# Decoder attention stage: where a sample's turned probabilities lie, and the order of scores, products, block transpositions and copies

## The chip, the cores and the metric

The kernel runs on one core of a Trainium2 chip. The metric is the device time of one execution in microseconds (us). The core has TensorE (matrix products), VectorE, ScalarE, GpSimd and SyncE; each works through its own queue in order, and they meet through semaphores. TensorE's results go to PSUM, here eight banks of 512 float32 columns for each of 128 partitions.

## The reference

One inference step of a two-layer decoder, for a prompt of 256 tokens and for 8 samples of one new token each. The first layer mixes by convolution, the second by latent attention; each is followed by a mixture of 32 experts and a gated term. Of the second layer's attention this matters:

- For the prompt, 16 heads: scores of 256 by 256 with a causal mask, a softmax by rows, and the product with the values.
- For each sample, the cached rows of 2048 past tokens (a latent of 256 numbers and a rotary key of 32) are picked by a page table. Scores of 16 heads against all of them, a softmax, and the weighted sum of the latents:

```
s_past = einsum('shc,tc->hst', ql, cp) + einsum('shr,tr->hst', qp, kp)
prob = softmax(concatenate([s_past, s_new]) * SCALE)
o_lat = einsum('hst,tc->shc', prob[..., :n_past], cp) + ...
```

## The kernel before, in words

The program is a sequence of blocks; each engine has its own list of instructions in each. The change is in the block of `attention` (line 2685), which is followed by `outputs_stage` (line 2944) with its own block and by the second mixture of experts. `outputs_stage` handles the last sample's softmax and product itself; the change does not touch it, nor `probs_turned` (line 2924), which it still calls.

In `attention` one turn of the loop over b handles sample b and two prompt heads, h = 2b and 2b + 1, so there are eight turns.

**A sample.** Its 128 times 16 cached rows, 128 partitions by 16 KB of latents and 2 KB of keys (2.36 MB in all), are gathered from memory by two indirect DMAs that GpSimd issues (`load_cache`, line 2675) into one of two rooms in SBUF, by b modulo 2. The gather for sample b waits until the output product of sample b - 2 has left that room (line 2719). VectorE turns the rows in 32 by 32 blocks in five parts (`blocks_turned`, line 2802): four of the latents, one of the keys; the first part waits for the gather. The five parts have one room, which all samples share. TensorE forms the scores in five groups, one for each part (`sample_scores`, line 2754), into banks 4 to 7. VectorE takes their maximum (`sample_max`, line 2828), ScalarE the exponential (`sample_exp`, line 2875, through `by_rows`). TensorE turns the 64 by 1024 probabilities in eight transposes into bank 4 (`sample_turn`, line 2768), ScalarE copies them to SBUF (`sample_turned`, line 2881), TensorE multiplies them with the latents into bank 1, columns 0 to 255 (`sample_out`, line 2772), and ScalarE copies that out (`sample_copy`, line 2885).

**A prompt head.** TensorE forms scores in bank 2 or 3 (`head_scores`), VectorE adds the mask and takes the row maxima (`head_mask`, line 2811), ScalarE the exponentials and row sums (`head_exp`), VectorE the reciprocals (`head_invert`, line 2824), ScalarE multiplies by them (`head_divide`, line 2862), TensorE turns the result in three transposes (`head_turn`, line 2736), ScalarE copies it out (`head_turned`), and TensorE forms the product of both heads with the values in bank 0, columns 0 to 255 (`heads_out`, line 2743), which ScalarE copies out (`heads_copy`, line 2889).

The order on each engine is written out by hand. In turn b of the loop:

- TensorE (lines 2780 to 2795): turn and output product of sample b - 1; scores of sample b, groups 0 and 1; first head turn; group 2; second head turn; groups 3 and 4; the heads' product; scores of the next two heads.
- VectorE (lines 2835 to 2847): both masks; first part transposed; first reciprocal; second part; second reciprocal; parts 3 to 5; the sample's maximum.
- ScalarE (lines 2893 to 2907): exponential of head h; the copy of the turned probabilities of sample b - 1; exponential of head h + 1; both divisions; the output copy of sample b - 1; the copies of both turned heads; the exponential of sample b; the heads' output copy.

Of the kernel before, what the change touches and what calls it, by code (L numbers as in the profile page):

```python
# [24 lines left out]
P = 128  # L25
D = 1024
DC = D // P
SEQ = 256
# [264 lines left out]
def col(s, name, rows=slice(None)):  # L293
    a, n = CONST[name]
    return s.const[rows, a:a + n]
# [2389 lines left out]
def attention(nc, s, io, QT, KT, V, ccT, qlat, qpe, caches, idx, top, total, ob, oT, probs, sc, q_room, sample):  # L2685
# [11 lines left out]
    with ExitStack() as ctx:  # L2697
# [16 lines left out]
        with nc.Block() as block:  # L2714
# [11 lines left out]
            @block.tensor  # L2726
            def _(pe):
                def head_scores(h):
                    if h >= 2:
                        pe.wait_ge(s.head_pt.sem, s.head_pt.at(h - 1))  # L2730
                    for i, (a, n) in enumerate(tiles):
                        last = pe.matmul(s.ps[:, 2 + h % 2, a:a + n], QT[:, h, i * P:(i + 1) * P], KT[:, h, 0:n],
                                         start=True, stop=True)
                    last.then_inc(s.head_qk.sem, 1)

                def head_turn(h):
                    pe.wait_ge(s.head_p.sem, s.head_p.at(h + 1))
                    for k in range(3):
                        last = pe.transpose(s.ps[:, 2 + h % 2, k * P:(k + 1) * P], pr[:, h % 2, k * P:(k + 1) * P],
                                            col(s, "ident"))  # L2740
                    last.then_inc(s.head_turned.sem, 1)

                def heads_out(b):
                    pe.wait_ge(s.head_pt.sem, s.head_pt.at(2 * b + 2))
                    if b >= 1:
                        pe.wait_ge(s.head_oe.sem, s.head_oe.at(b))
                    for i, (at, first, rows) in enumerate(((0, 0, SEQ), (P, SEQ, P))):
                        for a in range(2):
                            h, r = 2 * b + a, VH * a
                            last = pe.matmul(s.ps[r:r + VH, 0, at:SEQ], V[i][:, h * VH:(h + 1) * VH],  # L2750
                                             pT[:, a, first:first + rows], start=(i == 0), stop=(i == 1))
                    last.then_inc(s.head_o.sem, 1)

                def sample_scores(b, n):
                    pe.wait_ge(s.att_blocks.sem, s.att_blocks.at(parts * b + n + 1))
                    for a in range(blocksT[n].shape[2]):
                        d = 2 * n + a
                        first = (BLOCKS * b + d) * H
                        for c in range(2):
                            for g in range(PER):  # L2760
                                rows = slice(32 * g, 32 * g + 32)
                                last = pe.matmul(s.ps[32 * c:32 * c + 32, 4 + g, 0:SEQ], q_room[rows, first:first + 32],  # L2762
                                                 blocksT[n][rows, 8 * c:8 * c + 8, a, :],
                                                 start=(d == 0), stop=(d == BLOCKS - 1))
                    if n == parts - 1:
                        last.then_inc(s.att_qk.sem, 1)

                def sample_turn(b):
                    pe.wait_ge(s.att_exp.sem, s.att_exp.at(b + 1))
                    probs_turned(pe, s, spr).then_inc(s.att_turned.sem, 1)  # L2770

                def sample_out(b):
                    pe.wait_ge(s.att_pt.sem, s.att_pt.at(b + 1))
                    if b >= 1:
                        pe.wait_ge(s.att_oe.sem, s.att_oe.at(b))
                    sample_product(pe, s, spT, caches[b % 2][0]).then_inc(s.att_o.sem, 1)

                head_scores(0)
                head_scores(1)
                for b in range(NB):  # L2780
                    h = 2 * b
                    if b >= 1:
                        sample_turn(b - 1)
                        sample_out(b - 1)
                    sample_scores(b, 0)
                    sample_scores(b, 1)
                    head_turn(h)
                    sample_scores(b, 2)
                    head_turn(h + 1)
                    sample_scores(b, 3)  # L2790
                    sample_scores(b, 4)
                    heads_out(b)
                    if b < NB - 1:
                        head_scores(h + 2)
                        head_scores(h + 3)

            @block.vector
            def _(dve):
                link = chained(dve, s.dve)
                V_ = nc.vector  # L2800

                def blocks_turned(b, n):
                    if n == 0:
                        dve.wait_ge(s.cache_in[b % 2].sem, s.cache_in[b % 2].at(32 * (b // 2 + 1)))
                        if b >= 1:
                            dve.wait_ge(s.att_qk.sem, s.att_qk.at(b))
                    c, r = caches[b % 2]
                    src = c[:, :, 64 * n:64 * n + 64] if n < pairs else r[:, :, :]
                    V_.transpose(blocksT[n].rearrange("p j a r -> p j (a r)"), src).then_inc(s.att_blocks.sem, 1)  # L2809

                def head_mask(h):
                    dve.wait_ge(s.head_qk.sem, s.head_qk.at(h + 1))
                    if h >= 2:
                        dve.wait_ge(s.head_exp.sem, s.head_exp.at(h - 1))
                    V_.scalar_tensor_tensor(out=sc[h % 2][:, :], in0=s.ps[:, 2 + h % 2, 0:3 * P], scalar=SCALE,
                                            in1=col(s, "mask"), op0=ALU.mult, op1=ALU.add)\
                        .then_inc(s.head_s.sem, 1)
                    dve.wait_ge(s.head_s.sem, s.head_s.at(h + 1))
                    V_.tensor_reduce(mx[:, h % 2, 0:1], sc[h % 2][:, 0:P], AX.X, ALU.max)
                    link(V_.tensor_reduce(mx[:, h % 2, 1:2], sc[h % 2][:, P:3 * P], AX.X, ALU.max))  # L2820
                    V_.tensor_scalar(mx[:, h % 2, :], mx[:, h % 2, :], -1.0, None, ALU.mult)\
                        .then_inc(s.head_max.sem, 1)

                def head_invert(h):
                    dve.wait_ge(s.head_exp.sem, s.head_exp.at(h + 1))
                    V_.reciprocal(sm[:, h % 2, :], sm[:, h % 2, :]).then_inc(s.inverted.sem, 1)

                def sample_max(b):
                    dve.wait_ge(s.att_qk.sem, s.att_qk.at(b + 1))
                    link(V_.tensor_reduce(top[0:64, b:b + 1], s.ps[0:64, 4:8, 0:SEQ], AX.XY, ALU.max))  # L2830
                    V_.tensor_scalar(bias[0:64, b:b + 1], top[0:64, b:b + 1], -SCALE, None, ALU.mult)\
                        .then_inc(s.att_max.sem, 1)

                V_.memset(total[64:P, :], 0.0)
                for b in range(NB):
                    h = 2 * b
                    head_mask(h)
                    head_mask(h + 1)
                    blocks_turned(b, 0)
                    head_invert(h)  # L2840
                    blocks_turned(b, 1)
                    head_invert(h + 1)
                    blocks_turned(b, 2)
                    blocks_turned(b, 3)
                    blocks_turned(b, 4)
                    if b < NB - 1:
                        sample_max(b)
                s.n_link = link.made[0]

            @block.scalar  # L2850
            def _(act):
# [28 lines left out]

                def sample_turned(b):
                    act.wait_ge(s.att_turned.sem, s.att_turned.at(b + 1))
                    nc.scalar.copy(spT[:].rearrange("p i r -> p (i r)"), s.ps[:, 4, :]).then_inc(s.att_pt.sem, 1)

                def sample_copy(b):
                    act.wait_ge(s.att_o.sem, s.att_o.at(b + 1))
# [5 lines left out]

                for b in range(NB):
                    h = 2 * b
                    head_exp(h)
                    if b >= 1:
                        sample_turned(b - 1)
                    head_exp(h + 1)
                    head_divide(h)
                    head_divide(h + 1)  # L2900
                    if b >= 1:
                        sample_copy(b - 1)
                    head_turned(h)
                    head_turned(h + 1)
                    if b < NB - 1:
                        sample_exp(b)
                    heads_copy(b)

        for c in (s.head_qk, s.head_s, s.head_max, s.head_exp, s.inverted, s.head_p, s.head_turned, s.head_pt):
            c.ended(H)  # L2910
# [334 lines left out]
```

## Time and profile before

| | us |
|---|---|
| median of 3 runs | 1401.82 |
| lowest and highest run | 1390.42, 1402.33 |
| the profiled execution | 1389.52 |
| its span, first to last instruction | 1387.8 |
| attention stage in it, first head scores to the heads' last product | 724.7 to 829.7 |
| TensorE, VectorE, ScalarE busy over the span | 1137.4, 512.3, 319.5 |

A row of a timeline gives the start in us from the span's start, the duration, the engine, the line, the operation, output and input tiles with their shapes, how many instructions were merged, and in brackets the engine's idle time before with what ended it. PE is TensorE, PEld its weight loads, DVE VectorE, ACT ScalarE, POOL GpSimd, SP SyncE. A matrix product in float32 shows as two instructions, so one score group is x32 and two are x64. `cacheT` and `uT` hold the transposed parts, `s_probs` and `s_probsT` the probabilities of a sample and the turned ones. A granted clock of 1.00 is 2.4 GHz, 0.50 is 1.2 GHz.

### The profile page before, as it was taken

The page shows a single profiled execution, that of the slowest core. Times are in us where ns is not written, and L with a number is a line of the kernel's source. Part 1 is how long each engine was busy: PE and PEld are TensorE (multiplying, and loading weights), DVE is VectorE, ACT ScalarE, POOL GpSimd, SP SyncE. Part 2 cuts the span into 40 slices and gives each one's busy share as a digit, 9 for nine tenths or more (in the row PEclk, how much of TensorE's full clock was granted, in tenths as well). Part 3 has the DMA queues.
Part 4 walks back from the last instruction along what each step waited for, and adds up shares of the span by engine and source line. Part 5 has one row for each costly group of instructions (what it writes and reads, how often), then busy time and mean ns, then how long its engine had stood idle before and what let it go on. Part 6 is the DMA issues. An engine that isn't in the chain of part 4 may idle for free. (4 is left out here: it accounts for less than half of the span.)

```text
span 1387.8 us, 26628 instructions
## 1 busy us (share of the span) xinstructions
PE 1137.4 (82%) x11489; PEld 706.3 (51%) x11489; DVE 512.3 (37%) x1383; ACT 319.5 (23%) x809; POOL 57.8 (4%) x84
## 2 busy tenths in 40 slices
PE   8999998857859676799988889998957859667687
PEld 7766664524425333368764457654524425333355
DVE  3883523212213122155756762622212212112145
ACT  4564321100101101133214540321100101101133
POOL 0110000000000000001011100000000000000000
PEclk9999999978979888899978999999988969878999
DMA  9545499999999999998024448599999999999990
GB/s 328 175 183 217 177 402 426 427 426 425 428 427 426 427 427 425 423 359 285 1 90 170 162 148 339 218 378 425 427 427 426 427 426 427 426 426 425 425 341 32
DMA packets 61681, 464.20 MB, mean 334 GB/s; under 512 B 17789, under 2 KB 29082, under 8 KB 34655
## 3 DMA queue, kind: packets, MB, share of 16 engines
q1 hardware_dynamic: 52414, 338.10, 59.7%
q0 software_dynamic: 8992, 123.74, 21.5%
q8 instruction: 95, 1.56, 0.5%
q10 hardware_dynamic: 144, 0.52, 0.1%
q14 instruction: 36, 0.29, 0.1%
HBM read 460.80 MB, written 2.49 MB: 334 GB/s over the span
## 5 line engine op out<-in xcount | busy, mean ns | idle before, releaser
L1040 PE MATMUL ps<-area,uT 128*32 128x256 f32 x2560 | 180.4, 442 | 89.7 <-DMA area<-in_w_exp_up_dram 86.4
L1040 PE MATMUL ps<-area,xsT 128*32 128x256 f32 x2048 | 147.6, 452 | 89.6 <-DMA area<-in_w_exp_up_dram 89.6
L1913 DVE TENSOR_TENSOR hidden<-silu,ps 128x128 f32<-128x128 f32 x72 | 20.7, 288 | 480.4 <-ACT silu L1766 480.4
L1040 PEld LDWEIGHTS ps<-area,uT 128*32 128x32 f32 x2560 | 90.8, 126 | 175.2 <-DMA area<-in_w_exp_up_dram 95.9
L1052 PE MATMUL ps<-area,hiddenT 128*32 128x256 f32 x2304 | 149.0, 401 | 20.2 <-issue 14.6
L1040 PEld LDWEIGHTS ps<-area,xsT 128*32 128x32 f32 x2048 | 75.0, 129 | 160.2 <-DMA area<-in_w_exp_up_dram 98.3
L1818 DVE COPY y<-ps 32x256 f32<-32x256 f32 x140 | 58.3, 416 | 181.7 <-PE ps L1052 179.9
L1392 PE MATMUL ps<-sel,u_rows 128*128 128x256 f32 (+3 forms) x480 | 124.3, 385 | 0.0
L1766 ACT ACTIVATE silu<-ps 128x128 f32<-128x128 f32 x72 | 20.0, 278 | 452.0 <-PE ps L1040 451.9
L1052 PEld LDWEIGHTS ps<-area,hiddenT 128*32 128x32 f32 x2304 | 71.7, 114 | 86.5 <-issue 34.0
L1392 PEld LDWEIGHTS ps<-sel,u_rows 128*128 128x128 f32 (+1 forms) x480 | 77.5, 188 | 44.7 <-issue 37.2
L1750 ACT COPY y<-ps 32x256 f32<-32x256 f32 x140 | 51.2, 366 | 155.2 <-PE ps L1052 154.3
L1596 PE MATMUL ps<-share,y 128*128 128x264 f32 (+1 forms) x288 | 83.9, 413 | 1.8 <-DVE hT L1801 1.5
L1596 PEld LDWEIGHTS ps<-share,y 128*128 128x128 f32 (+1 forms) x288 | 48.3, 189 | 37.2 <-issue 26.6
L1007 POOL DMA_DIRECT2D area<-in_w_exp_down_dram x50 | 26.7, 534 | 842.7 <-issue 643.9
L2081 PE MATMUL ps<-uT,area 128*128 128x264 f32 x256 | 58.6, 387 | 0.0
L1801 DVE TENSOR_TENSOR hT<-ps,hT 128x264 f32<-128x264 f32 x144 | 53.6, 409 | 5.0 <-PE ps L1596 4.9
L2081 PEld LDWEIGHTS ps<-uT,area 128*128 128x128 f32 x256 | 48.1, 190 | 8.7 <-DMA area<-in_w_ple_gate_dram 0.3
L2809 DVE STREAM_TRANSPOSE cacheT<-area 128x1024 f32<-128x1024 f32 x32 | 38.0, 1222 | 2.1 <-DMA area<-in_cache_kpe_dram,cache_rows 2.1
L2762 PE MATMUL ps<-cacheT,uT 32*32 32x256 f32 x1024 | 36.4, 409 | 2.7 <-DVE cacheT L2809 2.7
L592 PE MATMUL ps<-uT,area 128*128 128x264 f32 x160 | 36.6, 388 | 0.9 <-DVE conv_acc_sb L775 0.9
L592 PEld LDWEIGHTS ps<-uT,area 128*128 128x128 f32 x160 | 30.1, 190 | 6.7 <-DVE conv_acc_sb L775 1.3
(420 smaller groups left out, 1285.7 us busy)
## 6 DMA issues: line engine op xcount, KB each, us to landing
area<-in_w_exp_gate_dram SPq DMA_DIRECT2D x62, 2048.0 KB, 27.3
area<-in_w_exp_up_dram SPq DMA_DIRECT2D x62, 2048.0 KB, 33.8
area<-in_w_exp_down_dram POOLq DMA_DIRECT2D x50, 2048.0 KB, 15.3
area<-in_w_exp_down_dram SPq DMA_DIRECT2D x12, 2048.0 KB, 21.5
area<-in_conv_w_in_dram SPq DMA_DIRECT2D x8, 1024.0 KB, 21.9
area<-in_w_ple_gate_dram SPq DMA_DIRECT2D x8, 1024.0 KB, 17.5
area<-in_conv_w_out_dram SPq DMA_DIRECT2D x1, 4096.0 KB, 26.1
area<-in_w_exp_gate_dram SPq DMA_DIRECT2D x4, 1024.0 KB, 22.2
```

The lines of the kernel that those rows point to most:

```text
L592: done = pe.matmul(s.ps[:, pair(m) + half, 0:T], w_in[:, k, a:a + P], s.uT[:, k, :], start=(k == 0), stop=(k == DC - 1))
L1007: engine.dma_start(down_view(s, slot).rearrange("p j d -> p (j d)"), src.rearrange("a p n -> (a p) n"))\
L1040: last = pe.matmul(s.ps[SLOT * j:SLOT * (j + 1), bank, 0:2 * P].rearrange("p (a f) -> p a f", a=2), xT[:, k, :], up[:, :, k, j * P:(j + 1) ...
L1052: last = pe.matmul(s.ps[SLOT * g:SLOT * (g + 1), bank, 0:q], hidden[:, SLOT * j:SLOT * (j + 1)], down[:, j, g * q:(g + 1) * q], start=(j = ...
L1392: last = pe.matmul(s.ps[:, bank, (c % 2) * WIDE + at:(c % 2 + 1) * WIDE], rows_of(m, t, c), m.sel[0:rows, t, at:WIDE], start=(t == 0), sto ...
L1596: pe.matmul(s.ps[:, 6 + c % 2, 0:T], y[0:rows, quad % 2, c * P:(c + 1) * P], share[0:rows, 0, :], start=True, stop=True).then_inc(s.comb_m ...
L1750: last = nc.scalar.copy(y[a:a + SLOT, (e // PER) % 2, g * q4:(g + 1) * q4], s.ps[SLOT * g:SLOT * (g + 1), 3 + e % 2, 0:q4])
L1801: V.tensor_tensor(s.hT[:, c, :], s.ps[:, 6 + c % 2, 0:T], s.hT[:, c, :], ALU.add)\
L1818: last = V.tensor_copy(y[a:a + SLOT, (e // PER) % 2, g * q4:(g + 1) * q4], s.ps[SLOT * g:SLOT * (g + 1), 3 + e % 2, 0:q4])
L2081: mm = pe.matmul(s.ps[:, banks[c], 0:T], w[:, k, c * P:(c + 1) * P], s.uT[:, k, :], start=(n == 0), stop=(n == DC - 1))
L2762: last = pe.matmul(s.ps[32 * c:32 * c + 32, 4 + g, 0:SEQ], q_room[rows, first:first + 32], blocksT[n][rows, 8 * c:8 * c + 8, a, :], start= ...
L2809: V_.transpose(blocksT[n].rearrange("p j a r -> p j (a r)"), src).then_inc(s.att_blocks.sem, 1)
```

## The change

The turned probabilities of a sample no longer go to bank 4, but in four transposes each to columns 256 to 511 of banks 0 and 1; the turn waits for the heads' output copy (which reads bank 0) and for the previous sample's output copy (which reads bank 1). ScalarE's copy reads both halves. TensorE forms the first score group of sample b between the turn and the output product of sample b - 1. VectorE transposes the first part of a sample ahead of both masks, and the second part ahead of the first reciprocal. On ScalarE the copy of the turned probabilities goes ahead of the first head's exponential, the sample's output copy ahead of the divisions, and the heads' output copy ahead of the sample's exponential.

```diff
--- before.py
+++ after.py
@@ -2767,7 +2767,14 @@
 
                 def sample_turn(b):
                     pe.wait_ge(s.att_exp.sem, s.att_exp.at(b + 1))
-                    probs_turned(pe, s, spr).then_inc(s.att_turned.sem, 1)
+                    pe.wait_ge(s.head_oe.sem, s.head_oe.at(b + 1))
+                    if b >= 1:
+                        pe.wait_ge(s.att_oe.sem, s.att_oe.at(b))
+                    for j in range(8):
+                        a = SEQ + 64 * (j % 4)
+                        last = pe.transpose(s.ps[:, j // 4, a:a + 64], spr[:, j * P:(j + 1) * P],
+                                            col(s, "ident", slice(0, 64))[:, 0:64])
+                    last.then_inc(s.att_turned.sem, 1)
 
                 def sample_out(b):
                     pe.wait_ge(s.att_pt.sem, s.att_pt.at(b + 1))
@@ -2781,8 +2788,9 @@
                     h = 2 * b
                     if b >= 1:
                         sample_turn(b - 1)
+                    sample_scores(b, 0)
+                    if b >= 1:
                         sample_out(b - 1)
-                    sample_scores(b, 0)
                     sample_scores(b, 1)
                     head_turn(h)
                     sample_scores(b, 2)
@@ -2834,11 +2842,11 @@
                 V_.memset(total[64:P, :], 0.0)
                 for b in range(NB):
                     h = 2 * b
+                    blocks_turned(b, 0)
                     head_mask(h)
                     head_mask(h + 1)
-                    blocks_turned(b, 0)
+                    blocks_turned(b, 1)
                     head_invert(h)
-                    blocks_turned(b, 1)
                     head_invert(h + 1)
                     blocks_turned(b, 2)
                     blocks_turned(b, 3)
@@ -2880,7 +2888,7 @@
 
                 def sample_turned(b):
                     act.wait_ge(s.att_turned.sem, s.att_turned.at(b + 1))
-                    nc.scalar.copy(spT[:].rearrange("p i r -> p (i r)"), s.ps[:, 4, :]).then_inc(s.att_pt.sem, 1)
+                    nc.scalar.copy(spT[:].rearrange("p (a i) r -> p a (i r)", a=2), s.ps[:, 0:2, SEQ:2 * SEQ]).then_inc(s.att_pt.sem, 1)
 
                 def sample_copy(b):
                     act.wait_ge(s.att_o.sem, s.att_o.at(b + 1))
@@ -2892,19 +2900,19 @@
 
                 for b in range(NB):
                     h = 2 * b
-                    head_exp(h)
                     if b >= 1:
                         sample_turned(b - 1)
+                    head_exp(h)
                     head_exp(h + 1)
+                    if b >= 1:
+                        sample_copy(b - 1)
                     head_divide(h)
                     head_divide(h + 1)
-                    if b >= 1:
-                        sample_copy(b - 1)
                     head_turned(h)
                     head_turned(h + 1)
+                    heads_copy(b)
                     if b < NB - 1:
                         sample_exp(b)
-                    heads_copy(b)
 
         for c in (s.head_qk, s.head_s, s.head_max, s.head_exp, s.inverted, s.head_p, s.head_turned, s.head_pt):
             c.ended(H)
```

## Rows read from the trace of the kernel before

**Rows 1.** Waits of the attention stage: who waited for whom, us in total, times, longest.
```profile
POOL area L2680 <- PE ps L2939: 71.9, 6, 17.1
...
DVE cacheT L2809 <- DMA area<-in_cache_kpe_dram,cache_rows: 2.1, 4, 0.7
```

**Rows 2.** Timeline, sample 1: start us, us, engine, line, operation, tiles, shapes, idle before.
```profile
740.53 0.70 PE L2927 MATMUL ps<-const,s_probs 64*128 64x64 f32 x8 [0.49 <-ACT s_probs L2919]
...
741.75 0.56 ACT L2883 COPY s_probsT<-ps 128x512 f32<-128x512 f32 x1
...
742.37 1.93 PE L2939 MATMUL ps<-area,s_probsT 128*32 128x256 f32 x32 [1.14 <-ACT s_probsT L2883]
...
744.23 1.96 PE L2762 MATMUL ps<-cacheT,uT 32*32 32x256 f32 x64
...
744.57 0.80 ACT L2865 ACTIVATE area<-area,row_sum 128x128 f32<-128x128 f32 x2 [0.39 <-DVE row_sum L2826]
...
745.28 0.35 ACT L2887 COPY area<-ps 128x256 f32<-128x256 f32 x1
...
749.73 1.22 DVE L2830 TENSOR_REDUCE s_max<-ps 64x1 f32<-64x1024 f32 x1 [2.33 <-PE ps L2762]
...
751.16 1.11 ACT L2919 ACTIVATE s_probs<-ps,s_bias 64x1024 f32<-64x1024 f32 x1 [2.48 <-DVE s_bias L2831]
751.31 0.56 DVE L2815 SCALAR_TENSOR_TENSOR area<-ps,const 128x384 f32<-128x384 f32 x1 [0.19 <-PE ps L2732]
```

**Rows 3.** Timeline of GpSimd: gathers that waited for a product (first and last).
```profile
744.61 0.94 POOL L2680 DMA_INDIRECT area<-in_cache_latent_dram,cache_rows  x1 [17.10 <-PE ps L2939]
745.85 0.95 POOL L2680 DMA_INDIRECT area<-in_cache_kpe_dram,cache_rows  x1 [0.31 <-issue]
...
810.32 0.94 POOL L2680 DMA_INDIRECT area<-in_cache_latent_dram,cache_rows  x1 [11.30 <-PE ps L2939]
```

**Rows 4.** Timeline of VectorE: first transpositions of samples 0, 2, 7; two maxima.
```profile
728.98 1.24 DVE L2809 STREAM_TRANSPOSE cacheT<-area 128x1024 f32<-128x1024 f32 x1
...
754.48 1.25 DVE L2809 STREAM_TRANSPOSE cacheT<-area 128x1024 f32<-128x1024 f32 x1 [0.45 <-DMA area<-in_cache_kpe_dram,cache_rows]
...
776.74 1.22 DVE L2830 TENSOR_REDUCE s_max<-ps 64x1 f32<-64x1024 f32 x1 [3.58 <-PE ps L2762]
...
788.63 1.22 DVE L2830 TENSOR_REDUCE s_max<-ps 64x1 f32<-64x1024 f32 x1 [2.33 <-PE ps L2762]
...
820.38 1.25 DVE L2809 STREAM_TRANSPOSE cacheT<-area 128x1024 f32<-128x1024 f32 x1 [0.64 <-DMA area<-in_cache_kpe_dram,cache_rows]
```

**Rows 5.** Line 2680, the gather's issue: time from issue to landing, 16 issues.
```profile
DMA to landing us min/median/max: 7.8/8.3/8.9
```

**Rows 6.** Timeline of TensorE: scores of sample 0, products, end of the stage.
```profile
730.27 3.67 PE L2762 MATMUL ps<-cacheT,uT 32*32 32x256 f32 x64 [2.67 <-DVE cacheT L2809]
...
754.26 2.82 PE L2939 MATMUL ps<-area,s_probsT 128*32 128x256 f32 x32 [1.14 <-ACT s_probsT L2883]
...
819.96 3.61 PE L2939 MATMUL ps<-area,s_probsT 128*32 128x256 f32 x32 [1.14 <-ACT s_probsT L2883]
...
825.39 0.55 PE L2739 MATMUL ps<-const,area 128*128 128x128 f32 x3
...
828.82 0.87 PE L2750 MATMUL ps<-area 128*64 128x256 f32 x8
```

**Rows 7.** Stretches: us, busy PE, PEld, DVE, ACT, POOL, granted clock, DMA share, GB/s.
```profile
741.00:754.00 13.00, 10.50 (x210) 6.24 (x208) 10.24 (x21) 7.74 (x24) 1.89 (x2) 1.00 0.48 184
...
733.00:734.00 1.00, 1.00 (x25) 0.19 (x10) 1.00 (x2) 0.00 (x0) 0.00 (x0) 0.50 0.29 115
...
821.00:822.00 1.00, 1.00 (x16) 0.42 (x11) 1.00 (x3) 0.29 (x1) 0.00 (x0) 0.50 0.00 0
```

**Rows 8.** Timeline of SyncE after the attention stage: weights of the next stage.
```profile
830.37 0.85 SPq L1007 DMA_DIRECT2D area<-in_w_exp_down_dram  x2
...
849.86 0.33 SPq L1001 DMA_DIRECT2D area<-in_w_exp_gate_dram  x1
```

## The prediction

> **What bounds the kernel now.** I read the waits of the attention stage first. Two of them belong together: GpSimd, which starts each sample's gather of cached rows, waits for the output product of the sample two before (line 2939), and VectorE's block transposition (line 2809) waits four times for a gather to land, by 0.7 us at most [rows 1]. So the gather is already as long as the work that hides it. The timeline of a sample shows the other circle [rows 2]: scores of sample b end, VectorE takes their maximum (749.73), ScalarE the exponential (751.16), TensorE turns the probabilities, ScalarE copies them out of bank 4, TensorE forms the output product, and only then the next scores begin, since they overwrite bank 4. In the sample at 740.53 TensorE has nothing from the end of the turn (741.23) to the product (742.37): 1.14 us.
>
> The GpSimd timeline gives the gather's start [rows 3], the VectorE timeline the start of the first transposition, which is the landing where it waited [rows 4]: 744.61 to 754.48 is 9.87 us, 810.32 to 820.38 is 10.06 us (first and last of the four; the other two are 10.10 and 9.78). I take **9.95 us** from gather start to landing. The smaller part of the pair starts 1.24 us after the first [rows 3]; over all sixteen issues 7.8 to 8.9 us pass from issue to landing [rows 5], so the eight gathers land 9.0 to 10.1 us from their start. Between samples 2 and 7 the first transpositions stand (820.38 - 754.48) / 5 = **13.18 us** apart.
>
> The time after the stage does not absorb a change of its length: SyncE starts the next stage's first expert weights when the attention block is left (830.37) and the streams of gate and up weights from 849.86 on [rows 8], behind TensorE's work of that stage. What the attention gains or loses I pass on one to one.
>
> **The change part by part.** Removed is the tie between scores and copy: the turned probabilities go to columns 256 to 511 of banks 0 and 1, so the first of five score groups can run between the turn and the product. TensorE's gap of 1.14 us is then filled. Eight transposes in each turn and one copy of 512 columns remain as they are (0.70 and 0.56 us [rows 2]); I give the two-bank copy the same price; were it that of two such copies, the 0.56 more would lie in the idle ahead of the first scores that is worked out below. The turn now also waits for two copies. That of the previous sample's output is done some 5 us before (745.28, against an exponential at 751.16 ahead of the next turn). That of the heads' output is moved ahead of the sample's exponential on ScalarE: 0.35 us for a copy of that size [rows 2], behind a heads' product of 0.87 us [rows 6] and while VectorE is at the maximum (1.22 us). Free as long as both together don't outlast the maximum; without that cover 0.35 us a sample. ScalarE's copy of the sample's output moves ahead of the divisions (0.35 us again); behind it wait the divisions (0.80 us each), and behind those the head turns. That one is not free, and I count it in the last term below.
>
> What is added is a wait. In VectorE's queue the first transposition of a sample moves ahead of both masks. Before, the masks (751.31 to 754.48 less 0.45 of waiting, 2.72 us [rows 2, 4]) ran while the gather was still landing. Now VectorE stands at the gather with both masks behind it, and behind the masks ScalarE's exponentials and TensorE's head turns. On TensorE the product of sample b-1 is moved behind the first scores of sample b, which need that transposition. And the product of b-1 is what releases the gather of b+1 on GpSimd's queue. So a circle closes once per sample that before took two samples to close:
>
> gather start to landing 9.95 [rows 3, 4]; first transposition to first score matmul 1.29 (728.98 to 730.27 [rows 4, 6]); first score group; product; and 0.31 to the next gather (744.30 to 744.61 [rows 2, 3]).
>
> The last two prices depend on TensorE's granted clock, and rows show both levels. At 2.4 GHz two score groups take 1.96 us, so one 0.98, and the product 1.93 [rows 2, 7]: circle 14.46. At 1.2 GHz two groups take 3.67, so one 1.84, and the product 3.61 [rows 6, 7]: circle 17.00. Which holds? TensorE now idles between the turn and the landing. From landing to the first head turn I work out 6.0 us below at full clock, 7.9 at the low one; 4.30 less 0.87 more bring the last scores, and maximum, exponential and turn 3.5: 12.9 or 14.8 in all, against a first score matmul at 14.46 + 1.29 or 17.00 + 1.29. About 3 us of idle are left, more than the 1.14 of before. The nearest row is sample 0: after 2.67 us without a matmul the clock is still 0.50 at the end of its 3.67 us [rows 6, 7]. After the gap of 1.14 us the products took from 1.93 (full clock) over 2.82 to 3.61 us [rows 2, 6]; five of the seven were longer than 1.93, most of them low for a part only. I go three quarters of the way to the low end, **16.3 us**, and keep 14.46 and 17.00 for the range.
>
> The sum:
> - Start. Sample 0 has landed long ago; its first transposition fills VectorE's wait for the first head scores, so all that follows comes 1.2 us earlier. The turn at 740.53 moves to 739.33 and ends at 740.03; one score group 0.98, product 1.93: end 742.94 instead of 744.30. **-1.36.**
> - Five circles, samples 2 to 7: 5 x (16.3 - 13.18) = **+15.6** (ends 6.4 and 19.1).
> - End. From landing of sample 7 to the end of the heads' product it is 829.69 - 820.38 = 9.31 now, of which the last 4.30 begin with the first head turn [rows 4, 6]. After the change that turn waits for its division: at full clock 1.25 + 2.72 + 1.25 + 0.80 = 6.0 (transposition, masks, transposition, division), at the low clock 1.29 + 1.84 + 3.61 + 0.35 + 0.80 = 7.9 (to the first matmul, scores, product, copy, division). That gives 10.3 or 12.2, so 1.0 or 2.9 more; three quarters of the way, **+2.4**.
>
> Together +16.6 (6.0 at full clock, 20.6 at the low one). The profiled execution took 1389.52 us (span 1387.8), which gives 1406.1. It is 12 us below the median of the runs, 1401.82; one other run was at 1390.42, two at 1402. On the median the forecast is 1401.82 + 16.6 = **1418 us**.
>
> On the gather I weighed a rule. The rows say 9.0 to 10.1 us in all eight cases. The Trainium skill, DMA: Bandwidth & Descriptors, in the section on the anatomy of one DMA on the gpsimd path, fits a transfer at about 2.0 us plus its bytes over 436 GB/s; for the 2.36 MB of one sample that is an estimate of 7.4 us. The traces do not bear that out for this gather; by that rule the sum would come out as in the third rival.
>
> **The rivals.**
> 1. *The same circle, clock low through every restart.* The idle before the landing is as long as that of sample 0, where the clock stayed low throughout. +20.6: 1422 us. Against it: most products of before were low for a part only. Chance 0.18.
> 2. *The same circle at full clock.* +6.0: 1408 us. For it: two products of seven ran full after 1.14 us of idle. Against it: the idle grows to some 3 us. Chance 0.13.
> 3. *Not slower: the gather lands early enough.* The place is VectorE's first transposition; it decides at a landing within 13.18 - 4.51 = 8.67 us of the start, at full clock. Then the work alone sets the pace. The maxima at 776.74 and 788.63 [rows 4], with a sample at full clock between them that did not wait for its gather, stand 11.89 apart; I keep 11.9 for the new order: -1.36 + 5 x (11.9 - 13.18) + 1.0 = -6.8, 1395 us. Against it: no gather of the eight came under 9.0 us. Chance 0.07.
> 4. *The reorder changes nothing that counts*: turned halves are there, but what TensorE gains and what the masks lose cancel. Within 3 us of before, 1402 us. Against it: the gather's start hangs on the product that the change puts behind it. Chance 0.04.
>
> **How the numbers follow.** The forecast has the remaining 0.58, with a spread of some 4 us. About 1%, 14 us, is what a measurement of this kernel can tell from no change. Slower by over 1%: rival 1 nearly whole (0.16) and two thirds of the forecast (0.39): 0.55. Within 1%: the rest of the forecast, rivals 2 and 4, most of 3: 0.41. Faster by over 1% needs more than rival 3 gives; 0.04 is left for it, as the runs of one kernel lie 12 us apart. The range goes from 1398 (which holds the forecast on runs like the profiled one, 1406, and rival 2 on the median) to 1424 (rival 1 on the median); outside stay rival 3 and what lies in the tails of the others.
>
> **What would show it.** VectorE's first transposition waits on the gather in nearly every sample from 2 on, by 2 to 4 us instead of 0.7 at most; gather starts stand 14.5 to 17 us apart instead of 13.1; the masks start after that transposition; TensorE's idle moves from before the product to before the first score group, with 0.50 in the granted clock there; the outputs stage starts near 847 instead of 830. The forecast is wrong if the gathers land under 8.7 us from their start, if gather starts stand 13 us apart or less, or if the stage gets longer and the end of the kernel does not follow.

## The result, and the profile after

The changed kernel takes 1418.24 us (median of 4 runs, 1414.02 to 1422.26); the kernel before, with one more run, 1399.05. The ratio is 1.0158, 95% interval 1.012 to 1.0195: slower by 1.2 to 2.0%, where 1418 us was forecast. The profiled execution took 1414.02 us, its span is 1412.3.

| | before | after |
|---|---|---|
| attention stage, us from the span's start | 724.70 to 829.69 | 731.10 to 852.58 |
| its length | 104.99 | 121.48 |
| rest of the span | 1282.8 | 1290.8 |
| gather starts apart, last six, mean | 13.14 | 16.49 |
| products of samples 0 to 6 | 1.93, 2.82, 2.68, 1.93, 3.37, 3.53, 3.61 | 1.93, 2.36, 3.36, 3.53, 3.64, 3.64, 3.64 |

The waits of the attention stage after (who waited for whom, us in total, times, longest), against [rows 1]:

```profile
POOL area L2680 <- PE ps L2947: 85.5, 6, 14.9
...
DVE cacheT L2817 <- DMA area<-in_cache_kpe_dram,cache_rows: 23.0, 6, 4.3
...
PE ps L2762 <- DVE cacheT L2817: 20.0, 7, 3.6
```

VectorE's wait for the gathers went from 2.1 us in four times to 23.0 us in six, one for each sample from 2 on. TensorE inherits it: of its 20.0 us, 18.8 lie ahead of the first score groups of samples 2 to 7, 2.59 to 3.59 each; the other 1.2 are in sample 0. GpSimd and VectorE after, first gather that waited for a product and the last; first maximum, and first transpositions of samples 2, 3 and 7, against [rows 3, 4]:

```profile
747.89 0.94 POOL L2680 DMA_INDIRECT area<-in_cache_latent_dram,cache_rows  x1 [13.98 <-PE ps L2947]
...
830.33 0.94 POOL L2680 DMA_INDIRECT area<-in_cache_latent_dram,cache_rows  x1 [14.85 <-PE ps L2947]
```

```profile
741.31 1.22 DVE L2838 TENSOR_REDUCE s_max<-ps 64x1 f32<-64x1024 f32 x1 [1.72 <-PE ps L2762]
...
758.07 1.25 DVE L2817 STREAM_TRANSPOSE cacheT<-area 128x1024 f32<-128x1024 f32 x1 [4.28 <-DMA area<-in_cache_kpe_dram,cache_rows]
...
773.11 1.25 DVE L2817 STREAM_TRANSPOSE cacheT<-area 128x1024 f32<-128x1024 f32 x1 [3.28 <-DMA area<-in_cache_kpe_dram,cache_rows]
...
840.26 1.25 DVE L2817 STREAM_TRANSPOSE cacheT<-area 128x1024 f32<-128x1024 f32 x1 [4.04 <-DMA area<-in_cache_kpe_dram,cache_rows]
```

From gather start to landing six samples take 9.18 to 10.18 us, 9.72 in the mean: the gather itself is no slower than before. TensorE's timeline after, against [rows 2, 6]: the stage's first head scores; the product of sample 0; the turn of sample 2, the first scores of sample 3 and the product of sample 2; the last product and the last heads' product:

```profile
731.10 2.90 PE L2732 MATMUL ps<-area 96*128 96x128 f32 x8 [1.03 <-PEq L2573]
...
745.66 1.93 PE L2947 MATMUL ps<-area,s_probsT 128*32 128x256 f32 x32
...
771.11 0.70 PE L2775 MATMUL ps<-const,s_probs 64*128 64x64 f32 x8 [0.48 <-ACT s_probs L2927]
774.41 1.96 PE L2762 MATMUL ps<-cacheT,uT 32*32 32x256 f32 x32 [2.59 <-DVE cacheT L2817]
776.29 3.36 PE L2947 MATMUL ps<-area,s_probsT 128*32 128x256 f32 x32
...
843.45 3.64 PE L2947 MATMUL ps<-area,s_probsT 128*32 128x256 f32 x32
...
851.71 0.87 PE L2750 MATMUL ps<-area 128*64 128x256 f32 x8
```

The gap between turn and product is gone where no gather binds (sample 0's product follows its scores at once), and the new gap sits between turn and scores: 771.81 to 774.41. The next gather follows the product's end, 779.65, at 779.97. Stretches of that circle (us, busy PE, PEld, DVE, ACT, POOL, granted clock, DMA share, GB/s), against [rows 7]:

```profile
771.00:772.00 1.00, 0.70 (x8) 0.57 (x8) 0.00 (x0) 0.20 (x2) 0.00 (x0) 1.00 0.69 283
...
773.00:774.00 1.00, 0.00 (x0) 0.00 (x0) 0.89 (x1) 0.00 (x0) 0.00 (x0) 0.50 0.00 0
...
778.00:779.00 1.00, 1.00 (x16) 0.54 (x12) 1.00 (x4) 0.00 (x0) 0.00 (x0) 0.50 0.00 0
...
780.00:781.00 1.00, 0.82 (x30) 0.30 (x10) 1.00 (x2) 1.00 (x5) 0.91 (x1) 1.00 0.00 0
```

The clock falls to 1.2 GHz inside the gap and stays there through first scores and product; 2.4 GHz is back when the pair is done. And the next stage starts later by what the attention got longer (and by 6.4 us that the attention itself began later), as SyncE's first weights show, against [rows 8]:

```profile
853.26 0.85 SPq L1007 DMA_DIRECT2D area<-in_w_exp_down_dram  x2
...
873.83 0.33 SPq L1001 DMA_DIRECT2D area<-in_w_exp_gate_dram  x1
```

### The profile page after: what moved, and what is told of

Same layout as the page of the kernel before. It is cut to its first block and busy times, and to the rows that moved or that the text cites. A ratio compares the mean times of both kernels' runs of the same rounds, so it can differ in the third digit from the quotient of the medians.

```text
span 1412.3 us, 26635 instructions
## 1 busy us (share of the span) xinstructions
PE 1149.2 (81%) x11489; PEld 710.5 (50%) x11489; DVE 511.9 (36%) x1383; ACT 319.9 (23%) x809; POOL 58.0 (4%) x84
## 5 line engine op out<-in xcount | busy, mean ns | idle before, releaser
L1052 PE MATMUL ps<-area,hiddenT 128*32 128x256 f32 x2304 | 149.2, 401 | 22.5 <-issue 16.5
L2762 PE MATMUL ps<-cacheT,uT 32*32 32x256 f32 x1024 | 41.2, 436 | 20.1 <-DVE cacheT L2817 20.0
L2081 PEld LDWEIGHTS ps<-uT,area 128*128 128x128 f32 x256 | 50.0, 198 | 9.8 <-issue 1.0
L2762 PEld LDWEIGHTS ps<-cacheT,uT 32*32 32x32 f32 x1024 | 16.8, 116 | 36.0 <-DVE cacheT L2817 26.0
## 6 DMA issues: line engine op xcount, KB each, us to landing
area<-in_w_exp_down_dram POOLq DMA_DIRECT2D x50, 2048.0 KB, 15.5
```

The costliest lines, as they stand in the source:

```text
L1052: last = pe.matmul(s.ps[SLOT * g:SLOT * (g + 1), bank, 0:q], hidden[:, SLOT * j:SLOT * (j + 1)], down[:, j, g * q:(g + 1) * q], start=(j = ...
L2081: mm = pe.matmul(s.ps[:, banks[c], 0:T], w[:, k, c * P:(c + 1) * P], s.uT[:, k, :], start=(n == 0), stop=(n == DC - 1))
```

## The experiments

Theory C is the circle of the prediction. Rival M lays the cost on VectorE's order alone, masks queued behind the gather. Lengths of the stage are from the profiled execution of each kernel, ratios from its runs against runs of the kernel before on the same chip.

### The product ahead of the scores again

```diff
-sample_scores(b, 0)
 if b >= 1:
     sample_out(b - 1)
+sample_scores(b, 0)
 sample_scores(b, 1)
```

> The changed kernel with one thing undone: on TensorE the product of sample b-1 again stands ahead of the first score group of sample b. Turned halves, VectorE's and ScalarE's new orders stay. Theory C (the circle: the product, moved behind scores that need the gather, releases the next gather): the circle spans two samples again. From landing, 13.6 us to the start of the product two samples later's release and 1.9 to 3.6 for it, plus 10.26, is 25.8 to 27.5 for two samples: gather starts 12.9 to 13.7 us apart (16.49 in the changed kernel, 13.14 before), attention stage 103 to 108 us (121.5 and 105.0), time within 4 us of the kernel before. Rival M (VectorE stands at the gather with both masks queued behind it, and that is what costs): nothing of it is undone here, gather starts stay 16 us apart and the stage 118 to 122 us.

Stage 105.75 us, ratio 0.9992 (0.9969 to 1.0015): the loss is gone, with VectorE still standing at gathers, four times and 11.8 us in all. Gather starts after the stage's first product (GpSimd's timeline, four of six), and the one slow product (TensorE's):

```profile
750.82 0.94 POOL L2680 DMA_INDIRECT area<-in_cache_latent_dram,cache_rows  x1 [13.70 <-PE ps L2947]
762.24 0.94 POOL L2680 DMA_INDIRECT area<-in_cache_latent_dram,cache_rows  x1 [9.24 <-PE ps L2947]
779.67 0.94 POOL L2680 DMA_INDIRECT area<-in_cache_latent_dram,cache_rows  x1 [15.23 <-PE ps L2947]
...
820.24 0.94 POOL L2680 DMA_INDIRECT area<-in_cache_latent_dram,cache_rows  x1 [10.83 <-PE ps L2947]
```

```profile
816.41 3.54 PE L2947 MATMUL ps<-area,s_probsT 128*32 128x256 f32 x32 [0.67 <-ACT s_probsT L2891]
```

They stand 11.42, 17.43, 11.42, 16.13 and 13.02 us apart, because the circle spans two samples: one runs free, the next waits. The mean, (820.24 - 750.82) / 5 = 13.88 us, lies 0.2 above what I expected. Six of the seven products take 1.93 us. Rival M falls as the cause of the loss: its order is all there, and the loss is not.

### The masks ahead of the first transposition again

```diff
-blocks_turned(b, 0)
 head_mask(h)
 head_mask(h + 1)
-blocks_turned(b, 1)
+blocks_turned(b, 0)
 head_invert(h)
+blocks_turned(b, 1)
 head_invert(h + 1)
```

> The changed kernel with the other thing undone: VectorE again does both masks ahead of a sample's first block transposition, and the second transposition between the reciprocals. TensorE's order stays changed (first scores ahead of the product). Theory C: the circle goes through gather, first transposition, first scores and product, and the masks are not in it, so gather starts stay 16 to 17 us apart (16.49 in the changed kernel), the stage 117 to 122 us; VectorE's waits on the gather become shorter by the 2.7 us of the masks, from 2.6 to 4.3 to 0 to 2, and nothing is won. Rival M (the masks queued behind the wait cost): gather starts return to 13 us, the stage to 105, and the time to that of the kernel before.

Ratio 1.0178 (1.0133 to 1.0223): nothing is won. Gather starts are 16.78 us apart in the mean, as C has it, and VectorE's waits shrink to 6.3 us in all, 1.7 at most. The stage, 127.91 us, is longer than the 122 that I gave as the most: without a gather to wait for, sample 1 already loses, as its first scores now wait for both masks (the first gather that waited for a product starts 22.45 us after the stage's start, against 16.79 in the changed kernel). This run alone does not show the circle: with a third room, in the last but one section of the experiments, the same orders take 14.7 to 16.1 us a sample though no gather is waited for. GpSimd, first and last of six; then TensorE, which waits for the transposition behind the masks:

```profile
751.68 0.94 POOL L2680 DMA_INDIRECT area<-in_cache_latent_dram,cache_rows  x1 [19.64 <-PE ps L2947]
...
835.57 0.94 POOL L2680 DMA_INDIRECT area<-in_cache_latent_dram,cache_rows  x1 [13.53 <-PE ps L2947]
```

```profile
780.91 1.96 PE L2762 MATMUL ps<-cacheT,uT 32*32 32x256 f32 x32 [4.24 <-DVE cacheT L2817]
```

### TensorE kept at work through the gap

```diff
 sample_turn(b - 1)
+for _ in range(6):
+    pe.matmul(s.ps[:, 4, 0:SEQ], col(s, "ident"), s.const[:, 0:SEQ], start=True, stop=True)
 sample_scores(b, 0)
```

> The changed kernel with six extra products of 128x128 by 256 columns on TensorE between a sample's turn and the next first scores, into bank 4, which those scores overwrite; 2.8 us at 2.4 GHz, less than the idle of 2.6 to 3.6 us there. Nothing else changes. Theory C with a share of the clock: the granted clock stays at 1.00 through first scores and product, the product takes 1.93 instead of 2.4 to 3.6 us and the circle 14.5 instead of 16.49; the stage 110 to 113 us (121.5), time 9 to 12 us shorter than the changed kernel. If the low clock is not part of it, or the clock falls all the same, the circle stays at 16.3 to 17 and the stage at 120 to 123. If the extra products outlast the landing, the circle grows with them.

Stage 112.54 us, ratio 1.0057 (1.0022 to 1.0093): 8.9 us of the 16.5 come back by work that computes nothing. TensorE's timeline (extra products, first scores, product), a stretch in the product, and first and last gather start:

```profile
759.93 2.86 PE L2792 MATMUL ps<-const 128*128 128x256 f32 x12
763.45 1.10 PE L2762 MATMUL ps<-cacheT,uT 32*32 32x256 f32 x32 [0.67 <-DVE cacheT L2819]
764.48 1.93 PE L2949 MATMUL ps<-area,s_probsT 128*32 128x256 f32 x32
```

```profile
765.00:766.00 1.00, 1.00 (x24) 0.59 (x20) 0.93 (x5) 0.71 (x4) 0.00 (x0) 1.00 0.00 0
```

```profile
752.11 0.94 POOL L2680 DMA_INDIRECT area<-in_cache_latent_dram,cache_rows  x1 [16.77 <-PE ps L2949]
...
825.29 0.94 POOL L2680 DMA_INDIRECT area<-in_cache_latent_dram,cache_rows  x1 [12.58 <-PE ps L2949]
```

All seven products take 1.93 us, the clock in the stretch is 1.00, and the circle is 73.18 / 5 = 14.64 us, where the prediction's full-clock end was 14.46. The rest, 7.6 us over the kernel before, is the circle itself, and in it some 2.8 us are the price of the extra products in sample 1, where there was no gap to fill. The Trainium skill, TensorE: Matmul & The Clock Gate, in the section on HAM oscillation, describes a loop that waits on a DMA in each turn and restarts its products at the low rate. This pair of runs agrees: 3.53 to 3.64 us in the last four products of the changed kernel, 1.93 with the gap filled.

### A shorter gather

```diff
 for dst, src in zip(caches[b % 2], (latent_rows, kpe_rows)):
     pool.indirect_dma_start(...).then_inc(s.cache_in[b % 2].sem, 16)
+    if b >= 2:
+        return
...
-dve.wait_ge(s.cache_in[b % 2].sem, s.cache_in[b % 2].at(32 * (b // 2 + 1)))
+dve.wait_ge(s.cache_in[b % 2].sem, s.cache_in[b % 2].at(32 + 16 * (b // 2)))
```

> The changed kernel with a shorter gather: for samples 2 to 7 the keys are not gathered again (the scores use the keys of samples 0 and 1), only the latents. From gather start to landing it should be 8.1 to 8.4 us instead of 10.1. Theory C: the circle shrinks by just that, from 16.49 to 14.6 to 14.9 us, and the stage by five to six times 1.7, to 112 to 114 us. If something other than the gather's way sets the pace (waits of the turn on its two banks, the new order on ScalarE), gather starts stay 16 us apart. Rival M would shrink here as well: this run sizes the gather's share and does not tell C from M.

The size was wrong, the direction held. Without the keys the gathers land 8.49 to 9.56 us after their start, 9.16 in the mean, not 8.1 to 8.4: leaving the second transfer out saves 0.56 us, not 1.7. The expectation had taken the landing of the latents from the changed kernel, whose trace puts it 8.1 to 8.4 us after their issue; alone they land 8.5 to 9.5 us after it. Both transfers of a gather raise the same semaphore, so the trace may put a landing of the keys down to the latents; no run shows whether it does. The circle went from 16.49 to 79.41 / 5 = 15.88 us, that is by 0.61, near what the gather lost. The changed kernel itself, run once more below, has 16.31, so the saving is known to some 0.2 us. Stage 116.59 us, ratio 1.0106 (1.0075 to 1.0137). First and last gather start, first and last landing:

```profile
750.49 0.94 POOL L2680 DMA_INDIRECT area<-in_cache_latent_dram,cache_rows  x1 [13.99 <-PE ps L2949]
...
829.90 0.94 POOL L2680 DMA_INDIRECT area<-in_cache_latent_dram,cache_rows  x1 [15.44 <-PE ps L2949]
```

```profile
760.05 1.25 DVE L2819 STREAM_TRANSPOSE cacheT<-area 128x1024 f32<-128x1024 f32 x1 [3.67 <-DMA area<-in_cache_latent_dram,cache_rows]
...
839.20 1.25 DVE L2819 STREAM_TRANSPOSE cacheT<-area 128x1024 f32<-128x1024 f32 x1 [3.40 <-DMA area<-in_cache_latent_dram,cache_rows]
```

### No gathers from sample 2 on, in both orders

```diff
-for b in range(1, NB):
-    if b >= 2:
-        pool.wait_ge(s.att_o.sem, s.att_o.at(b - 1))
-    load_cache(pool, s, io, caches, idx, b)
+load_cache(pool, s, io, caches, idx, 1)
...
-dve.wait_ge(s.cache_in[b % 2].sem, ...)
+if b < 2:
+    dve.wait_ge(s.cache_in[b % 2].sem, s.cache_in[b % 2].at(32))
```

The new order:

> The changed kernel with the gathers of samples 2 to 7 left out (they use the rows of samples 0 and 1), so no sample from 2 on waits for one. This is the new order without the circle. Its first samples show the pace without the gather: maxima 11.1 us apart (741.31 and 752.39 in the changed kernel). Theory C: all samples keep 11.1 us at full clock, the stage takes 86 to 92 us (121.5 with gathers), time 28 to 35 us below the changed kernel and 12 to 18 below the kernel before. Rival (the new order costs by itself, through waits on banks 0 and 1 or ScalarE's order): samples 13 us apart or more even so, stage above 100.

Stage 90.84 us, ratio 0.9897 (0.9863 to 0.9931); samples 11.1 us apart (maxima of samples 1 and 6, VectorE's timeline):

```profile
748.66 1.22 DVE L2836 TENSOR_REDUCE s_max<-ps 64x1 f32<-64x1024 f32 x1 [1.78 <-PE ps L2759]
...
804.33 1.22 DVE L2836 TENSOR_REDUCE s_max<-ps 64x1 f32<-64x1024 f32 x1 [1.80 <-PE ps L2759]
```

The order before:

> The kernel before with the same gathers left out. It waited 0.7 us at most for one, so little goes: maxima 11.9 (full clock) to 13.5 us apart as now, stage 100 to 105 us (105.0), time 0 to 5 us below the kernel before. Its distance to the same cut of the changed kernel is what the new order is worth where no gather binds: 10 to 16 us by theory C. If the kernel before was held back by its gathers more than its waits show (through the clock, or a later product), the stage falls to 95 or less.

Stage 107.83 us, 2.8 longer than with its gathers, ratio 1.0012 (0.9983 to 1.0041). My range missed it by 3 us: now all seven products take 3.19 to 3.61 us, where with gathers two had taken 1.93, the time at full clock. So the gather does not hold the old order back; what remains is its own pace, with the gap of 1.14 us and the low clock (TensorE's timeline):

```profile
770.05 3.61 PE L2937 MATMUL ps<-area,s_probsT 128*32 128x256 f32 x32 [1.14 <-ACT s_probsT L2881]
```

So without gathers the new order is worth 107.83 - 90.84 = 17.0 us; with them it costs 16.5.

### A third room for the gathered rows

The output weights are not read until the next stage. Here their room takes every third gather, and the weights are loaded after sample 5's product instead of ahead of the stage.

```diff
-if b >= 2:
-    pool.wait_ge(s.att_o.sem, s.att_o.at(b - 1))
+if b >= 3:
+    pool.wait_ge(s.att_o.sem, s.att_o.at(b - 2))
...
+caches = caches + [(up_room(s, PLE_SLOT)[:, 0:J * KL]..., up_room(s, PLE_SLOT)[:, J * KL:CACHE]...)]
...
+sp.wait_ge(s.att_o.sem, s.att_o.at(6))
+sp.dma_start(w_o, io["w_o"][0]...).then_inc(s.attn_in[4].sem, 16)
```

The rooms and their semaphores are counted modulo 3 in the places that are left out here.

With the new order:

> The changed kernel with a third room for gathered rows, in the place of the output weights, which are loaded after the product of sample 5 instead of ahead of the stage (4 MB, some 10 us at the rate of the other weight loads, ahead of the stage's end by some 20 us). A gather now waits for the product three samples before, not two, so the circle closes once in two samples: 16.5 us for two, below the 11.1 us a sample that the work takes. Theory C: gathers land before they are waited for, samples 11.1 us apart, stage 86 to 95 us, time 10 to 18 us below the kernel before: faster than both. The gathers' traffic is all there, so if it were their bytes that slowed the stage, or if gathers two deep land later, the stage stays above 100. If the late load of the output weights is not hidden, the first product of the next stage waits for it, some us.

Stage 89.58 us, median 1380.07 us, ratio 0.9897 (0.9865 to 0.993): faster than both kernels, with all its gathers. VectorE waits for none of them, all products take 1.93 us, and samples stand 11.08 us apart. Maxima of samples 1 and 6; the late load of the weights; the next stage's first product, whose wait is the 0.72 us that the changed kernel has there too. The weights land 13.8 us after their issue, at 818.1, 2.6 us ahead of the stage's end: hidden, but with little to spare, where I had counted on some 10:

```profile
753.60 1.22 DVE L2842 TENSOR_REDUCE s_max<-ps 64x1 f32<-64x1024 f32 x1 [1.77 <-PE ps L2766]
...
808.98 1.22 DVE L2842 TENSOR_REDUCE s_max<-ps 64x1 f32<-64x1024 f32 x1 [1.77 <-PE ps L2766]
```

```profile
804.30 0.41 SPq L2728 DMA_DIRECT2D area<-in_w_o_dram  x1
```

```profile
821.48 3.69 PE L2998 MATMUL ps<-oT,area 128*128 128x256 f32 x16 [0.72 <-PEq L2716]
```

With the order before:

> The kernel before with the same third room and the late load of the output weights. Its gathers were waited for by 0.7 us at most: by theory C little changes, stage 100 to 105 us, time 0 to 5 us below the kernel before. The distance to the three rooms with the new order, 8 to 15 us, is the change's own worth once the circle is open.

Stage 105.08 us, ratio 1.0005 (0.9984 to 1.0026): the room alone is worth nothing. Products again take 1.93 to 3.61 us. With three rooms the change is worth 105.08 - 89.58 = 15.5 us of the stage, a little more than I expected.

### Which part pays once the circle is open

Both runs keep the three rooms and undo one part of the new order, with the edits of the first two experiments.

> Three rooms with the new order, but on TensorE the product again ahead of the first score group. With the circle open this shows what that part of the change is worth alone. TensorE then waits for ScalarE's copy of the turned halves between turn and product, about 0.9 us a sample. If the clock holds at 2.4 GHz, samples are 11.4 us apart (the undisturbed samples of the run with the product first and two rooms stood 11.42 apart), the stage 91 to 93 us against 89.6 with the scores first. If the gap lets the clock fall as in the kernel before (products of 2.7 to 3.6 us), 12.5 to 13.5 us a sample, stage 98 to 105.

Stage 92.99 us, ratio 0.9912 (0.9878 to 0.9946), samples 11.43 us apart, all seven products at 1.93 us. First scores ahead of the product, the step that closed the circle, are worth 0.35 us a sample by the traces; the ratios, 0.9897 and 0.9912, do not tell the two apart. The other parts together (turned halves, VectorE's and ScalarE's new order) are worth 105.08 - 92.99 = 12.1 us against the old order in three rooms; no run tells them from each other. Maxima of samples 1 and 6, and a product with its gap:

```profile
749.14 1.22 DVE L2842 TENSOR_REDUCE s_max<-ps 64x1 f32<-64x1024 f32 x1 [2.12 <-PE ps L2766]
...
806.28 1.22 DVE L2842 TENSOR_REDUCE s_max<-ps 64x1 f32<-64x1024 f32 x1 [2.12 <-PE ps L2766]
```

```profile
741.79 1.93 PE L2952 MATMUL ps<-area,s_probsT 128*32 128x256 f32 x32 [0.68 <-ACT s_probsT L2895]
```

> Three rooms with the new order on TensorE (first scores ahead of the product), but VectorE again does both masks ahead of the first transposition. The first scores then wait for it: the turn ends 2.1 us after the maximum's bias, the transposition 4.1 us after it, so TensorE idles 2 us in each sample with the product queued behind the wait. Samples 13 to 14.5 us apart, stage 104 to 115 us: no better than the kernel before, which has the product in that place. If the masks' place does not matter, samples stay 11.1 us apart and the stage 90.

Stage 122.17 us, ratio 1.0168 (1.0137 to 1.02), samples 14.7 to 16.1 us apart: worse than I expected. The idle of 2.1 to 2.5 us ahead of the first scores comes with products of 2.5 to 3.6 us, a low clock that I had counted only in part. VectorE waits for no gather here, so this loss is not the circle's: with the scores first, the transposition must come ahead of the masks. TensorE, first scores and product:

```profile
775.39 1.96 PE L2766 MATMUL ps<-cacheT,uT 32*32 32x256 f32 x32 [2.49 <-DVE cacheT L2821]
777.28 3.53 PE L2952 MATMUL ps<-area,s_probsT 128*32 128x256 f32 x32
```

### The changed kernel once more

> The changed kernel once more, unaltered, for a second profile and more runs. Its first profiled execution had an attention stage 16.5 us longer than before, while the ratio of the runs says 17 to 27 us. If the rest is spread between executions, the stage comes out at 118 to 125 us again and the ratio nearer 1.012 to 1.016. If the change costs something outside the stage, the rest of the span (1290.8 us after, 1282.8 before) stays 6 us or more above that of the other kernels.

Stage 121.03 us, span 1412.2, ratio 1.0143 (1.0108 to 1.0178). The stage repeats to 0.5 us, its circle is (832.12 - 750.57) / 5 = 16.31 us. Landings of samples 2 and 7 (VectorE's timeline):

```profile
760.53 1.25 DVE L2817 STREAM_TRANSPOSE cacheT<-area 128x1024 f32<-128x1024 f32 x1 [4.07 <-DMA area<-in_cache_kpe_dram,cache_rows]
...
841.89 1.24 DVE L2817 STREAM_TRANSPOSE cacheT<-area 128x1024 f32<-128x1024 f32 x1 [3.88 <-DMA area<-in_cache_kpe_dram,cache_rows]
```

The rest of the span is 1291.2; over all profiled executions it lies between 1282.2 and 1293.3 in no order with the edits (1292.5 with the product first, 1284.6 in the old order without gathers). So 16 us are shown in the stage, 1.1 to 1.2% of the time; the lower ends of the two intervals, 1.012 and 1.0108, are there. What the ratios say beyond, a few us, I can't place.

## Why the prediction was right

By its own steps, with the landings of samples 2 and 7 as the marks; the last column is the changed kernel once more, whose stage runs from 732.64 to 853.67:

| step | forecast | measured | once more |
|---|---|---|---|
| start: landing of sample 2 after the stage's start | -1.36 | 26.97 - 29.78 = -2.81 | 27.89 - 29.78 = -1.89 |
| five circles | 5 x (16.3 - 13.18) = +15.6 | 82.19 - 65.90 = +16.3 | 81.36 - 65.90 = +15.5 |
| end: from the last landing to the heads' product | +2.4 | 12.32 - 9.31 = +3.0 | 11.78 - 9.31 = +2.5 |
| sum | +16.6 | 121.48 - 104.99 = +16.5 | 121.03 - 104.99 = +16.0 |

The mechanism is the one forecast. That the sum fits to 0.1 us is luck: the start came out 1.45 lower, circles and end 0.7 and 0.6 higher. Between two executions of the one kernel the steps differ by 0.5 to 0.9 us. That 1418 us and the median of 1418.24 agree is luck too: the forecast stood on a median of 1401.82, which one more run brought to 1399.05, and the interval of the ratio is 17 to 27 us, of which the stage shows 16 to 16.5.

- **The circle** is shown from three sides: with the product back in its place the loss goes, with a third room it turns into a gain, and a gather shorter by 0.56 shortens it by 0.61. Its parts, in the mean of the five circles: gather 9.68 (forecast 9.95), transposition to first matmul 1.30 (1.29, [rows 4, 6]), first scores 1.89, product 3.31, 0.31 to the next gather.
- **The clock** was to be low for three quarters of the pair's difference. First scores and product took 5.2 us together, where the two levels give 2.91 and 5.45, so it was nine tenths; the gather, 0.27 shorter than forecast, hid most of that. With the gap filled, 8.9 us of the loss went. The nearest row of the forecast, sample 0, was not a case of a clock that falls: it was at 0.50 before that idle began, as a stretch of the kernel before shows (columns as in [rows 7]). The fall came all the same, 1.00 at 771 and 0.50 at 773.

```profile
726.00:727.00 1.00, 1.00 (x5) 0.79 (x4) 0.61 (x2) 0.00 (x0) 0.70 (x2) 0.50 0.25 49
```

- **The start** gained more than I forecast. I had moved everything by the 1.2 us of a transposition. But the first score group also ran right behind the head scores (1.52 us at 733.93), while the clock was coming back, and left less for the time after: the first maximum stands 10.21 us after the stage's start, against 13.14. In the second execution the gain is 0.9 less, so its size is not known closely.
- **The end** was 0.6 larger in the first execution, where the last product was as slow as any (3.64), and 0.1 larger in the second, where it took 3.09.
- **One to one:** the stage after starts 853.26 - 830.37 = 22.9 us later, of which 6.4 were there when the attention began; this is within what the rest of the span does in all kernels.
- **Rivals.** Full clock needed the extra products. The early landing did not come: no gather of the changed kernel that was waited for landed under 9.1 us. The limit of 8.67 us in rival 3 did not fit its own time either: a landing there only keeps the samples 13.18 us apart, and 11.9 needs one at 11.9 - 4.51 = 7.4. The rule of the Trainium skill (DMA: Bandwidth & Descriptors, anatomy of one DMA on the gpsimd path) gives an estimate of 7.4 us, and of 6.8 for the latents' 2.10 MB alone; no run here agrees, with 9.18 to 10.18 and 8.49 to 9.56. Rival 1, all low, is nearest to the traces after the forecast. Rival 4, no change that counts, falls with the stage.

## What to carry to other kernels

Before an instruction is moved ahead of another, ask what the one that falls behind releases: here a product, moved behind scores that waited for a transfer, was the release of the next transfer, and two samples of slack became one. A wait on one engine can also cost TensorE's clock: here waits of about 3 us came with products of up to 3.64 instead of 1.93 us. Where a reorder loses through such a circle, look for one more buffer before undoing it: a room that stands idle turned 16 us of loss into 15 of gain.

## What I had not expected of the hardware

With a gap of 0.67 us ahead of each product, all seven products of a stage took 1.93 us (product first, three rooms), but with two rooms one of seven took 3.54 after the same gap. With a gap of 1.14 us five of seven took longer than 1.93 before, and all seven without gathers. So the length of that one gap does not settle the clock. The smaller of the two transfers of a gather, 0.26 MB, adds 0.56 us to the landing in the mean, though its issue starts 1.24 us after the first.
